# Idle products, earlier sums, an earlier register load and a wider last norm in a hybrid decoder step

## What was changed

Five edits. PE gets a helper `idle_products(n, bank)` that makes n products of the identity by itself, without a wait, into a bank that nobody reads then: 20 behind the last sum of norm 1, 20 behind the sums of norm 2, 28 behind the counting of positions in the router, and 12 between the overflow block and the sums of norm 4. PE begins the sums of norm 2 when the first chunk of X has been added, and waits for all eight only ahead of its idle products, whose bank 6 is one of those that DVE reads. ACT, DVE and PE load the overflow number ahead of the last two experts; the branch stays where it was. The last norm of DVE multiplies X by the gain in one operation over all chunks before the root is there, and then multiplies by the reciprocal in two operations of four chunks.

```diff
             def norm(i):
                 for c in range(KC):
                     norm_part(i, c)
+
+            def idle_products(n, bank):
+
+                for _ in range(n):
+                    t_.matmul(ps[:, bank, 0:P], ident[:, :], ident[:, :], start=True, stop=True)
...
             for c in range(KC - 2, KC):
                 norm_part(1, c)
+            idle_products(20, 6)
             pe.wait_ge(sem("root_ready"), 2)
...
                 mm.then_inc(used, 1)
+            pe.wait_ge(sem("resid_ffn"), 1)
+            norm(2)
             pe.wait_ge(sem("resid_ffn"), 8)
-            norm(2)
+            idle_products(20, 6)
 
             pe.wait_ge(sem("root_ready"), 3)
             pair(dense(KV0), XNS, n_split=8)
...
             mm.then_inc(sem("pos_made"), 1)
+            idle_products(28, 5)
             pe.wait_ge(sem("ht_ready"), 6)
...
                 expert_rest(pe.snap(p * 2 + 1), 1, True, True)
+            pe.wait_ge(sem("plan_ready"), 1)
+            any_more = pe.value_load(plan[0:1, 4 * E:4 * E + 1], min_val=E, max_val=E + 4)
             expert_rest(pe.snap(zero + (E - 2)), 0, True)
             expert_rest(pe.snap(zero + (E - 1)), 1, False)
-            pe.wait_ge(sem("plan_ready"), 1)
-            any_more = pe.value_load(plan[0:1, 4 * E:4 * E + 1], min_val=E, max_val=E + 4)
             with pe.If(any_more > E):
...
+            idle_products(12, 3)
             norm(4)
             pe.wait_ge(sem("root_ready"), 5)
```

The same move of the load is made on ACT and DVE. On DVE the last norm becomes:

```diff
             v.memset(cnt[:, 0:1], 0.0).then_inc(sem("moe_done"), 1)
-            norm(4, G_FIN, sem("xn_ready"))
+            link(v.tensor_tensor(TMP[:, :, :], X[:, :, :], vec[:, G_FIN, :].unsqueeze(2).to_broadcast([P, KC, NT]),
+                                 ALU.mult))
+            dve.wait_ge(sem("root_ready"), 5)
+            link(v.reciprocal(rstd[:, :], root[:, :]))
+            for k in range(2):
+                c4 = slice(4 * k, 4 * k + 4)
+                v.tensor_tensor(XN[:, c4, :], TMP[:, c4, :], rstd[:, :].unsqueeze(1).to_broadcast([P, 4, NT]), ALU.mult)\
+                    .then_inc(sem("xn_ready"), 4)
```

More of the change, by code:

```diff
@@ L910, in _ @@
                 expert_rest(act.snap(p * 2 + 1), True, True)
+            act.wait_ge(sem("plan_ready"), 1)
+            any_more = act.value_load(plan[0:1, 4 * E:4 * E + 1], min_val=E, max_val=E + 4)
             expert_rest(act.snap(zero + (E - 2)), True)
             expert_rest(act.snap(zero + (E - 1)), False)
-            act.wait_ge(sem("plan_ready"), 1)
-            any_more = act.value_load(plan[0:1, 4 * E:4 * E + 1], min_val=E, max_val=E + 4)
             with act.If(any_more > E):
@@ L1501, in _ @@
                 expert_rest(dve.snap(p * 2 + 1), True, True)
+            any_more = dve.value_load(plan[0:1, 4 * E:4 * E + 1], min_val=E, max_val=E + 4)
             expert_rest(dve.snap(zero + (E - 2)), True)
             expert_rest(dve.snap(zero + (E - 1)), False)
-            any_more = dve.value_load(plan[0:1, 4 * E:4 * E + 1], min_val=E, max_val=E + 4)
             with dve.If(any_more > E):
```

## What the kernel has to compute

```
x = x + s5_mixer(rmsnorm(x, g_mix[0]))            # scan over complex states, GELU, gated linear unit
x = x + swiglu(rmsnorm(x, g_ffn[0]))              # width 2816
kv = rmsnorm(x, g_kv) @ w_kv                      # shared keys and values
q  = rmsnorm(x, g_mix[1]) @ w_q
x = x + sliding_window_attention(q, kv) @ w_o     # window 128, sinks, relative bias
h = rmsnorm(x, g_ffn[1])
top-2 of 8 experts by h @ w_router; x = x + sum of gate * swiglu_expert(h)   # width 3584
y = rmsnorm(x, g_final)

rmsnorm(x, g) = x * rsqrt(mean(x*x) + 1e-6) * g
```

## The kernel as it stood

| | us |
|---|---|
| timed runs | 1605.78, 1606.36, 1606.58 |
| the profiled execution, its own time | 1608.89 |
| its span, first to last instruction | 1606.8 |
| PE busy | 1506.1 (94%) |
| DVE busy | 1257.1 (78%) |
| ACT busy | 999.1 (62%) |
| mean granted clock | 0.969 |

### Its profile

One profiled execution on the slowest core, in us unless ns is written; L12 is line 12 of the kernel. 1 busy time (PEld: TensorE's weight loads), 2 busy tenths in 40 slices (PEclk: granted clock), 3 DMA queues, 4 the chain that ended last, 5 costly groups with the idle time before them and its releaser, 6 DMA issues.

```text
span 1606.8 us, 23615 instructions
## 1 busy us (share of the span) xinstructions
PE 1506.1 (94%) x8293; PEld 1275.2 (79%) x8294; DVE 1257.1 (78%) x1532; ACT 999.1 (62%) x1315; POOL 121.1 (8%) x143
## 2 busy tenths in 40 slices
PE   2799989999898899999999999999999999999995
PEld 1788989999777688888878888887888888888884
DVE  7964565554566489899979989988989989999983
ACT  4444444433456467777757777776777777777772
POOL 3982003000100000000000000000000000000000
PEclk9798999999899999999999999999999999999997
DMA  2005588445413259999988999988999988999980
GB/s 103 27 1 200 204 131 309 177 171 183 152 58 139 79 227 362 368 354 364 348 308 324 360 366 351 360 312 311 361 370 346 363 328 336 361 367 356 364 320 28
DMA packets 61948, 423.68 MB, mean 264 GB/s; under 512 B 8302, under 2 KB 8454, under 8 KB 11665
## 3 DMA queue, kind: packets, MB, share of 16 engines
q1 hardware_dynamic: 58784, 412.37, 67.7%
q0 software_dynamic: 3056, 9.85, 3.0%
HBM read 415.31 MB, written 6.88 MB: 263 GB/s over the span
## 4 chain that ended last, share of the span: by engine, by line
PE 89%; DVE 7%; ACT 2%; issue 1%; DMA 0%; SPq 0%; DVEq 0%; ACTq 0%
PE ps L1715 26%; PE ps L1717 26%; PE ps L1716 26%; PE ps L1944 2%; PE ps L1957 2%; PE ps L1532 1%; PE ps L1596 1%; PE ps L1970 1%; PE ps L1627 1%; PE ps L1628 1%; PE ps L1568 1%; DVE XN L978 0%; ACT TM L625 0%; PE ps L1576 0%; DVE AM L1081 0%
## 5 line engine op out<-in xcount | busy, mean ns | idle before, releaser
L1204 DVE TENSOR_TENSOR WL<-raw,WH 128x1024 fp32r<-128x1024 f32 x774 | 908.0, 1222 | 120.7 <-ACT WH L662 120.0
L662 ACT CAST WH<-raw 128x1024 fp32r<-128x1024 f32 x774 | 772.3, 1047 | 176.4 <-PE ps L1717 176.3
L1715 PE MATMUL ps<-WH,XEH 128*128 128x512 f32 x896 | 361.1, 403 | 7.3 <-DVE WL L1204 7.3
L1717 PE MATMUL ps<-WH,XEL 128*128 128x512 f32 x896 | 353.3, 394 | 0.0
L1716 PE MATMUL ps<-WL,XEH 128*128 128x512 f32 x896 | 352.8, 394 | 0.0
L1715 PEld LDWEIGHTS ps<-WH,XEH 128*128 128x128 f32 x896 | 168.7, 188 | 44.1 <-DVE WL L1204 7.8
L1717 PEld LDWEIGHTS ps<-WH,XEL 128*128 128x128 f32 x896 | 169.1, 189 | 42.9
L1716 PEld LDWEIGHTS ps<-WL,XEH 128*128 128x128 f32 x896 | 169.0, 189 | 36.7
L1715 PE MATMUL ps<-WH,AFH 128*128 128x512 f32 x448 | 178.8, 399 | 0.0
L1717 PE MATMUL ps<-WH,AFL 128*128 128x512 f32 x448 | 176.7, 394 | 0.0
L1716 PE MATMUL ps<-WL,AFH 128*128 128x512 f32 x448 | 176.6, 394 | 0.0
(11 more groups left out here) (368 smaller groups left out, 1772.2 us busy)
## 6 DMA issues: line engine op xcount, KB each, us to landing
raw<-in_we SPq DMA_DIRECT2D x336, 1024.0 KB, 5.3
raw<-in_wd SPq DMA_DIRECT2D x51, 1024.0 KB, 4.8
bias_rows<-SC POOLq DMA_DIRECT2D x1, 3072.0 KB, 35.7
BIAS<-bias_rows POOLq DMA_DIRECT2D x16, 128.0 KB, 9.7
U<-in_xu SPq DMA_DIRECT2D x1, 1280.0 KB, 7.8
X<-in_xT SPq DMA_DIRECT2D x1, 1056.0 KB, 10.7
out_yT<-XN SPq DMA_DIRECT2D x2, 528.0 KB, 2.7
out_ks<-KCT POOLq DMA_DIRECT2D x1, 1024.0 KB, 9.3
```

Source lines behind the costliest of these rows:

```text
L662: a.copy(WH[tile[2] % SPLIT][:, cols], raw[slot_][:, cols]).then_inc(sem("hi_made"), 1)
L1204: v.tensor_tensor(WL[tile[2] % SPLIT][:, cols], raw[tile[2] % RING][:, cols], WH[tile[2] % SPLIT][:, cols].bitcast(F32), ALU.subtract).the ...
L1715: t_.matmul(out, sh, mh, start=first, stop=False)
L1717: return t_.matmul(out, sl, mh, start=False, stop=last)
```

## Timing with the edit

Run time stayed within half a per cent, down by 0.2%.

The changed kernel takes 1603.11 us (median of 20 runs, 1600.39 to 1607.2), the kernel before 1606.97 us (median of 20, 1603.29 to 1611.23). The ratio is 0.998, with a 95% interval of 0.9972 to 0.9988: faster by about 0.2%. It was measured twice more beside other runs of the kernel before: 1604.26 against 1606.03, ratio 0.999 (0.998 to 1.0), and 1603.71 against 1607.1, ratio 0.9982 (0.997 to 0.9993). The forecast was 1601.4 with the range 1598.6 to 1604.9; the time lies inside, 1.7 us above the forecast.

A forecast was written before the change was run, and what follows sets the result against it. PE was taken to bound the kernel, losing time where it waits or runs at half clock. Norm 1 -0.8, norm 2 -3.9, router -0.3 and end 0.0 sum to -5.0 from the median 1606.36: 1601.4 us, range 1598.6 to 1604.9.

The forecast's parts named there:

- Norm 1: Products behind norm 1: twenty idle products keep PE's clock up until DVE's XNL sets the pace, -0.8 us.
- The list at the prediction's end: Signs to check in the profile, among them gaps of about 1.4 us between groups of six products in both norms.
- Rival (b): Everywhere with low clock: half of every low stretch comes back, 9.3 us in all, 1597.1 us; chance 0.08.
- Norm 2: Norm 2: sums per chunk bring the root 3.0 us sooner; with products at full clock -4.3 together, -3.9 taken.
- Router: Router's gathers: 28 idle products give -1.3 us at full clock or +0.7 from half clock; middle taken, -0.3.
- End: From DVE's last addition on: earlier load, twelve idle products and the wide last norm together give 0.0 us.
- The load by itself: End: moving the overflow load gives about 0.9 us at the memset; the branch's 2.71 us gap stays.
- The forecast's +0.8: End: twelve idle products starting at half clock delay the sums, root at 1598.1 to 1599.8 against 1598.03, +0.8 us.
- The last norm: Behind the last root: two multiplications taking 2.52 us replace 3.32, -0.8 us.
- (a): Norm 2 and end: the earlier sums run at half clock, about -2.2 us in all, 1604.2 us; chance 0.17.
- (c): Router and end mainly: idle products stay at half clock and become the wait, +7.6 us, 1614.0 us; chance 0.04.
- (d): End: branch's fetch replaces the load's cost and the twelve products take the rest, total -3.3 us, 1603.1; chance 0.11.

The follow-up runs named there:

- experiment 3: Kernel before plus only the 28 idle products behind the router's counting: 1608.59 us against 1607.08, ratio 1.0003.
- Experiment 1: Kernel before with one edit, the sums of norm 2 starting at the first added chunk, no new idle products: 1604.96 us against 1607.08, ratio 0.998.
- experiment 2: Kernel before plus only 20 idle products behind the sums of norm 1 and 20 behind the late sums of norm 2: 1607.04 us against 1607.08.
- experiment 4: Kernel before with only the overflow load moved earlier and the last norm in wide operations, no idle products: 1604.84 us against 1607.08, ratio 0.999.
- experiment 5: Changed kernel without the twelve idle products at the end: 1600.76 us against 1606.03 for the kernel before, ratio 0.9968.
- experiment 10: Changed kernel with PE's loop over the first three pairs of experts written out: 1591.45 us against 1607.1 for the kernel before, ratio 0.9907.
- experiment 11: Changed kernel, end's twelve idle products replaced by earlier ones, more before down product and router's counting, 22 for the 28: 1602.03 us against 1607.1 before.
- experiment 12: Changed kernel with PE's expert loop written out and idle products moved or added where PE waits: 1585.92 us against 1607.1 for the kernel before.

## Afterwards

### Why the prediction held, and where it did not

**Norm 1: held.** Forecast -0.8. The step went from 14.05 to 13.57, and over the four executions without the products (14.05, 14.87, 13.57, 15.07) the mean is 14.39, so -0.8. The reason given is in the rows too: groups of six products, each released by XNL with 0.4 us of waiting, about 1.4 us from group to group. The list at the prediction's end called that 1.4 the gap; it is the period. The step does not always need the products: in experiment 3, which has none here, the clock was at 0.50 until 215.0, and the step took the same 13.57. Rival (b), half of the slow stretch, would be -2.0.

**Norm 2: held.** Forecast -3.9, measured -2.91 for the root and -1.22 for the tiles, -4.1 together; the root 5.59 behind the first square where 5.5 was worked out, the last of the tiles 17.70 behind it where it was 17.54. Experiment 1 showed that the sums need no idle products for it, and experiment 2 that the twenty products of norm 2 are worth 1.2 in the tiles (1.1 against the mean of the four executions without them, 12.37 to 13.61).

**Router: the term was mis-sized.** The forecast put -0.3, the middle between -1.3 and +0.7. There is no middle: the clock is either up when the 28 products begin or it is not. In the first profile it was up, and the step came to -1.3. In five of seven executions it was down, and the step was then 0.25 dearer than the 13.49 that it takes without them (mean of the five executions that lack them). A start at half clock cost 1.6 us more (8.10 against 6.52), not the 1.96 assumed. The step that failed is the choice of a mean over two states: by the two counts the term is (2 x -1.3 + 5 x 0.25) / 7 = -0.2, close by luck, and by its likelier state it has the other sign.

**End: the term of the load and the twelve products was mis-sized.** The load by itself: 0.9 us sooner at the memset was forecast, and it is 0.91 (2.95 for 3.86); in experiments 4 and 5 the branch's gap is still 2.73 and 2.83. By "Runtime: NRT & Kernel Launch" (section "Instruction fetch mechanics") of the Trainium skill a taken branch whose target page is not held waits until a DMA has fetched it; the trace agrees, with 2.7 us that the load had no share in and a packet of an instruction queue 0.9 us into the gap. Here is that queue's row of the DMA view, for 1588.6 to 1588.8 before and for 1583.0 to 1583.2 in the changed kernel:

```profile
q14 instruction: 1, 0.01, 15.2%
...
q14 instruction: 1, 0.01, 12.5%
```

A packet starts there 1.9 us behind the start of the addition in the four executions with the late load and 1.0 to 1.3 behind it in the ten others, so it moves with the branch.

The forecast's +0.8 is for the root, with the load's gain already in it. Measured, addition to root took 11.04 for 11.26: -0.2. Over the executions it is 0.0: 11.04, 11.01 and 11.09 with both edits, and 11.02 in the mean of the four with neither (10.64 to 11.26); in experiment 10 it took 11.77. Without the twelve products it is 10.39, 10.61 and 10.67, so by themselves they cost 0.5, and the load's 0.9 is worth only that much at the root: the sums that then begin sooner take 6.9 to 7.1 instead of 6.2 to 6.8. The products started at 1583.60, 1.49 behind PE's last scatter where 1.8 was assumed, at half clock, and took 4.80, inside the 4.64 to 5.35 given; the sums behind them, at full clock, took 4.95 where 5.0 was worked out.

The last norm: -0.8 forecast, -0.6 measured; the two multiplications took 2.43 for 3.32, but 0.14 more passes from the root to the first of them, and 0.15 more behind the last.

**From the sum to the median: this step failed.** The sum of -5.0 against the profiled pair lies near the 5.5 by which the spans differ, but by luck in part: the edited steps come to -6.7 in this pair (norm 1 -0.5, norm 2 -4.1, router -1.3, addition to root -0.2, behind the root -0.6), and the steps that are not touched give 1.2 back, attention alone 1.5. And the forecast carried the sum to the median unchanged, with the words that the work is the same. The medians differ by 3.9, 1.8 and 3.4 us. The profiled execution of before was 1.9 above its own median of 20; its attention took 126.70 where experiments 1 to 4, which do not touch it, took 124.6 in the mean. And the executions of the changed kernel fall to half clock elsewhere. The dense stage takes 188.6 when the clock holds in the short wait ahead of its down product and 190.1 when it falls there. With the twenty products of norm 1 in the kernel, and nothing done for that wait, it fell in six of eight executions (190.1 each); without them in one of four (191.2). That is 0.5 us of the gain given back in the mean. Attention was 0.3 dearer in the ten executions whose norms had idle products than in the four others. Together this takes the -5.6 that the edited steps come to over all executions (-0.8, -2.9, -1.1, -0.2, 0.0, -0.6) to some -4.8. The parts by themselves, experiments 1 to 4, differ by -2.1, 0.0, +1.5 and -2.2 in their medians, together some -2.9, without the twelve products. What lies between the -4.8 and the 3 us of the medians stays open: these are means over few executions, steps that are not touched spread by 3 us and more (attention 123.7 to 128.3, the start 204.4 to 208.0), and I have no run that tells why the idle products of norm 1 should move a later fall of the clock.

**The rivals.** (a) fell with experiment 1, whose sums were at 1.00. (b) fell with the norms' rows: half of the slow stretches would be -2.0 and -2.8, and they gave -0.8 and -1.1 to -1.2. (c), idle products late enough to make the kernel slower, did not come, but its direction was right for the router and the end: without the 28 and the twelve the kernel is 3.1 us faster in the same comparison (1601.18 against 1604.26). The two steps themselves show 0.4 and 0.3 of that (13.78 to 13.34, 11.01 to 10.67); the rest lies in steps that these products do not touch, and is part of what is open. (d) is out for its first half, as the memset came 0.9 sooner; but its second half came close, since nothing of that was left at the root.

### What to carry over

Idle products that began with the clock up kept it up in both norms and in the router, and at the end in two of the three profiled executions that had them there. Begun at half clock they cost more here than they returned. So they belong directly behind the last real product, ahead of the wait or the branch, and no more of them than the wait is long. Work that waits for a whole count though it could start with the first chunk is the first thing to look for: starting it early gave 2.9 us, more than all 80 idle products of the change together. Look in the timeline of the engine that bounds for gaps at the top of a loop, whatever releaser is named: writing out a loop with two such jumps gave 12.3 us here, more than all five edits.

### What was not expected of the hardware

PE's jump back to the top of its expert loop leaves it without work for 3.4 to 4.7 us, twice in every profiled execution that has the loop, the kernel before included, and the clock is at 0.50 for some microseconds behind it; written out, the experts take 11 us less and the kernel 12.3. The profile books these gaps on DVE's WL or on "issue". In each of these 24 gaps there is one packet of the instruction queue q8. It starts 0.8 to 2.2 us into the gap, and PE goes on 2.5 to 2.7 us behind the packet's start every time, so what varies lies ahead of the packet.

In experiment 11 the second pass had gaps of 4.08 and 2.15. There the view of the DMA queues, for 1095.7 to 1095.9 us, has

```profile
q8 instruction: 1, 0.02, 34.7%
```

0.2 us ahead of the start of the second gap, as the packet of experiment 10's fence lies in the first kind of gap. In experiment 12 no such packet of that queue runs between 826 and 832 us, and PE has no gap. This speaks for instruction fetch. But packets of that queue also run where PE is not held up, as in experiment 10 at 828.9 us, so what starts the packet late, and what holds PE for some 2.5 us behind it, stay open.

A wait of the same kind behaved in two ways from execution to execution: the same 28 products behind the same counting found the clock at 1.00 twice and at 0.50 five times, over kernels that are not all the same, and the changed kernel by itself once at 1.00 and twice at 0.50. A single profile shows one of these and does not tell that there is another.
